# Attention weights transposed by DMA from SBUF to SBUF instead of by TensorE and ScalarE copies

**Profiler page.** The page is one execution under the profiler, slowest core; times in us unless marked ns, Lnnn a source line. Parts: engine busy times, 40 slices in busy tenths (PEclk is TensorE's granted clock), DMA queues, the critical chain, the costliest instruction groups (busy, mean ns, idle before and its releaser), DMA issues.

```text
span 2558.6 us, 42009 instructions; the slowest of 8 cores (2543.4 to 2558.6 us)
## 1 busy us (share of the span) xinstructions
PE 2180.1 (85%) x11636; PEld 1047.7 (41%) x11636; DVE 1652.9 (65%) x2236; ACT 1077.8 (42%) x1978; POOL 1125.4 (44%) x1512
## 2 busy tenths in 40 slices
PE   0799999999999999999986789788878778788774
PEld 0344444444444444444433344344434334344331
DVE  0367455755576447734359888877588888878653
ACT  1233023311342034303236766656466766656431
POOL 2132002201130002202347777776677787777564
PEclk9999999999999999999989999899999989999987
DMA  7244465456544555556441124344643324435564
GB/s 182 35 74 74 69 80 73 71 77 87 72 69 74 68 82 73 75 65 84 66 62 26 26 39 62 55 75 71 95 70 48 58 38 65 65 58 87 97 116 97
DMA packets 62092, 182.92 MB, mean 71 GB/s; under 512 B 6832, under 2 KB 9136, under 8 KB 61872
## 3 DMA queue, kind: packets, MB, share of 16 engines
q0 software_dynamic: 52080, 162.22, 43.3%
q1 hardware_dynamic: 9792, 18.02, 2.3%
HBM read 334.03 MB, written 8.39 MB: 134 GB/s over the span
## 4 chain that ended last, share of the span: by engine, by line
PE 61%; DVE 13%; issue 11%; POOL 7%; ACT 5%; DMA 2%; DVEq 1%; SPq 0%; POOLq 0%; ACTq 0%
PE ps L588 9%; PE ps L641 8%; PE ps L618 8%; PE ps L624 8%; PE ps L761 7%; PE ps L654 4%; DVE BP L1120 4%; POOL SQQ L1237 3%; PE ps L771 3%; PE ps L781 2%; PE ps L710 2%; PE ps L724 2%; POOL MISC L1316 2%; PE ps L740 2%; DVE BP L1117 2%
## 5 line engine op out<-in xcount | busy, mean ns | idle before, releaser
L1316 POOL TENSOR_TENSOR MISC<-BP 128x512 bf16<-128x512 f32 (+3 forms) x640 | 595.2, 934 | 245.1 <-DVE BP L1120 103.0
L1210 POOL DMA_DIRECT2D RING<-wts x336 | 187.2, 558 | 893.3 <-PE ps L641 223.4
L904 ACT ACTIVATE ps<-ps 128x512 f32<-128x512 f32 (+3 forms) x640 | 331.0, 526 | 149.4 <-PE ps L710 146.8
L710 PE MATMUL ps<-XK,MISC 128*128 128x512 bf16 (+3 forms) x640 | 229.7, 362 | 170.1 <-DVE BP L1120 84.1
L1120 DVE TENSOR_TENSOR_SCAN BP<-ps,BP,CST 128x512 f32<-128x512 f32 x256 | 316.5, 1268 | 28.9 <-ACT ps L904 20.4
L1237 POOL TENSOR_TENSOR SQQ<-SQQ 128x512 f32<-128x512 f32 x168 | 220.7, 1313 | 201.2 <-ACT SQQ L836 200.8
L919 ACT COPY HTO<-ps 128x1024 bf16<-128x1024 bf16 (+1 forms) x320 | 272.3, 851 | 1.2 <-PE ps L724 0.9
L761 PE MATMUL ps<-HTA,RING 128*128 128x512 bf16 x1024 | 256.1, 399 | 15.4 <-ACT SI L948 9.6
L724 PE MATMUL ps<-CST,MISC 128*128 128x128 bf16 x2176 | 236.8, 226 | 10.5 <-POOL MISC L1316 10.1
L641 PE MATMUL ps<-XK,RING 128*128 128x512 bf16 x1024 | 229.7, 387 | 11.6 <-DVE XK L1058 11.6
L1117 DVE TENSOR_TENSOR_SCAN BP<-ps,CST 128x512 f32<-128x512 f32 (+3 forms) x256 | 202.1, 810 | 41.3 <-ACT ps L904 34.0
(11 more groups left out here) (91 smaller groups left out, 3367.9 us busy)
## 6 DMA issues: line engine op xcount, KB each, us to landing
RING<-wts POOLq DMA_DIRECT2D x240, 512.0 KB, 5.8
RING<-wts POOLq DMA_DIRECT2D x96, 320.0 KB, 5.0
H<-x SPq DMA_DIRECT2D x32, 256.0 KB, 12.4
y<-H SPq DMA_DIRECT2D x32, 256.0 KB, 5.0
SQQ<-pT POOLq DMA_DIRECT2D x4, 512.0 KB, 9.9
WP<-pT POOLq DMA_DIRECT2D x8, 256.0 KB, 6.2
HTO<-bs SPq DMA_DIRECT2D x2, 512.0 KB, 13.1
WP<-wst POOLq DMA_DIRECT2D x2, 256.0 KB, 16.2
```

The source lines that it names most:

```text
L710: pe.matmul(PS[z][:, x["c0"]:], lhsT=QT[x["hd"] % 2][:, x["ii"] * 128:(x["ii"] + 1) * 128], rhs=KT3[:, x["hd"], x["j"] * 512 + x["c0"]:(x[ ...
L904: act.activation(out=z, in_=z, func=AF.Sigmoid, scale=-float(SCALE)).then_inc(*done("sn_made", u))
L1316: pool.tensor_tensor(out=AA[u % 3][:, c0:], in0=before, in1=left, op=ALU.subtract).then_inc(*done("a_made", u))
```

**Old kernel.**

| what | value |
|---|---|
| median of 3 executions | 2556.22 us (2553.45 to 2556.87) |
| the profiled execution, its own time | 2559.66 us |
| span of its slowest core (core 4) | 2558.6 us |
| busy share of the span: TensorE (PE) / VectorE (DVE) / ScalarE (ACT) / GpSimd (POOL) | 85% / 65% / 42% / 44% |
| first and last start of a scores matmul (L710) | 1312.9 us, 2470.9 us |

**Task.**

```python
def stick_breaking(q, k, v):
    # A[t,s] = sigmoid(z_ts) * prod_{s<j<t} (1 - sigmoid(z_tj))
    for i in range(S // Q_BLOCK):
        q0 = i * Q_BLOCK
        k_end = q0 + Q_BLOCK
        qb, kb, vb = q[:, q0:k_end], k[:, :k_end], v[:, :k_end]
        z = jnp.einsum('bthd,bshd->bhts', qb, kb).astype(jnp.float32) * scale
        ...
        log_beta = jnp.where(causal, jax.nn.log_sigmoid(z), -jnp.inf)
        log_1m = jnp.where(causal, jax.nn.log_sigmoid(-z), 0.0)
        suffix = lax.cumsum(log_1m, axis=3, reverse=True) - log_1m
        a = jnp.exp(log_beta + suffix).astype(vb.dtype)
        outs.append(jnp.einsum('bhts,bshd->bthd', a, vb))
    return jnp.concatenate(outs, axis=1)

def reference(...):
    ...
            qg = hn @ b_w_in[j]
            q, gate = jnp.split(qg, 2, axis=-1)
            o = stick_breaking(q, k_sh, v_sh).reshape(B, S, B_WIDTH)
            mix = (o * jax.nn.silu(gate)) @ b_w_out[j]
        h = h + mix
        h = h + jax.nn.sigmoid(h @ ple_gate_w[i]) * (p[i] @ ple_w[i])
    return rmsnorm(h, final_g)
```

**Change tried.** The four transposes of a unit on TensorE and the copies out of PSUM on ScalarE are gone. Instead GpSimd writes the weights of two units side by side into one of four buffers of 128 x 1024, and SyncE's DMA queue transposes each such pair, 256 KB, from SBUF to SBUF: 320 transfers in all, whole pairs also on the diagonal. The two PSUM banks that held the transposed weights become score banks, so that there are five, and TensorE makes the scores three ticks ahead instead of two. The values start nine ticks after the first unit of four instead of seven, read a buffer from a ring of three instead of two, and the gating of a head follows eleven ticks after instead of nine. The stores of the result, also on SyncE's queue, are put in the same list of ticks. The scratch space for the descriptors of GpSimd's own DMA queue is set to 4096.

```diff
--- before.py
+++ after.py
@@ -129,6 +129,14 @@
 B_PHASES = range(8)
 N_HEADS = 8
 OG_RING = 10
+AA_PAIRS = 4
+AT_RING = 3
+Z_RING = 5
+Z_AHEAD = 3
+KEEP_AHEAD = 1
+VALUES_AT = 9
+GATE_AT = 11
+HEAD_END = GATE_AT - 3
 
 
 
...
@@ -415,7 +423,7 @@
 
 
 def program(C, widx):
-    nc = bass.Bass("TRN2", target_bir_lowering=False)
+    nc = bass.Bass("TRN2", target_bir_lowering=False, dynamic_dma_scratch_size=4096)
     es = ExitStack()
     C.begin(nc)
     done, at = C.done, C.at
@@ -439,7 +447,8 @@
     XK = sb("XK", [128, 16384], BF16)
     GV = sb("GV", [128, 16384], BF16)
     HTA = sb("HTA", [128, 8192], BF16)
-    HTO = sb("HTO", [128, 9216], BF16)
+    HTO = sb("HTO", [128, 8192], BF16)
+    AT_ALL = sb("AT_ALL", [128, AT_RING * 2048], BF16)
     RING = sb("RING", [128, NS * 2048], BF16)
     BP = sb("BP", [128, 4 * 513], F32)
     WP = sb("WP", [128, 1024], BF16)
@@ -487,14 +496,16 @@
     V3 = GV[:, :].rearrange("p (i f) -> p i f", f=1024)
     HTB = HT4[0]
     OG = [HTO[:, i * 512:(i + 1) * 512] for i in range(OG_RING)]
-    AT = [HTO[:, 5120:7168], HTO[:, 7168:9216]]
-    AT4 = [a.rearrange("p (k i t) -> p k i t", k=4, t=128) for a in AT]
+    AT_HALF = [[AT_ALL[:, s * 2048 + h * 1024:s * 2048 + (h + 1) * 1024].rearrange("p (c t) -> p c t", t=128) for h in range(2)]
+               for s in range(AT_RING)]
+    AT4 = [AT_ALL[:, s * 2048:(s + 1) * 2048].rearrange("p (i k t) -> p i k t", i=4, t=128) for s in range(AT_RING)]
     PTB = WP[:, :].rearrange("p (k t) -> p k t", t=512)
     P3 = BP[:, :].rearrange("p (i s) -> p i s", s=513)
     SIG, SIGE = SI[:, 0:512], SI[:, 512:1024]
     QT = [MISC[:, 0:512], MISC[:, 512:1024]]
     SG = [MISC[:, 1024 + i * 512:1024 + (i + 1) * 512] for i in range(3)]
-    AA = [MISC[:, 2560 + i * 512:2560 + (i + 1) * 512] for i in range(3)]
+    AA_PAIR = [HTO[:, 5120 + i * 1024:6144 + i * 1024] for i in range(3)] + [MISC[:, 3072:4096]]
+    AA = [AA_PAIR[i // 2][:, i % 2 * 512:(i % 2 + 1) * 512] for i in range(2 * AA_PAIRS)]
 
     SCALE = 1.0 / np.sqrt(128.0)
     units = attention_units()
@@ -506,6 +517,10 @@
     wplan = weight_plan(ticks, widx)
     slot_of = {w["key"]: w["slot"] for w in wplan}
     bank = {}
+
+    def at_sem(m):
+
+        return f"at{m // 2 % AT_RING}_{m % 2}"
 
     def cols(n):
 
@@ -701,7 +716,7 @@
         def scores(u):
 
             x = units[u]
-            z = u % 3
+            z = u % Z_RING
             take(z)
             if x["first"] and x["ii"] == 0:
                 pe.wait_ge(*at("q_made", x["b"], x["hd"]))
@@ -712,38 +727,26 @@
                 .then_inc(*done("z_acc", u))
             free[z] = at("p_made", u)
 
-        def turn_weights(u):
-
-            x = units[u]
-            tb = 3 + (u // 2) % 2
-            if u % 2 == 0:
-                take(tb)
-            pe.wait_ge(*at("a_made", u))
-            pv = PS[tb][:, :].bitcast(BF16).rearrange("p (i k t) -> p i k t", i=2, t=128)
-            for kb in range(x["c0"] // 128, 4):
-                i_ = pe.transpose(out=pv[:, u % 2, kb, :], in_=AA[u % 3][:, kb * 128:(kb + 1) * 128], identity=IDENT)
-                if kb == 3:
-                    i_.then_inc(*done("a_turned", u))
-            if u % 2 == 1:
-                free[tb] = at("at_made", u // 2)
-
         def values(n, kbs):
 
             x = units[4 * n]
+            ob = 5
             if x["first"] and kbs[0] == 3:
-                take(5)
+                take(ob)
                 if n == 0:
                     pe.wait_ge(*at("vv_made", 5, 1, 7))
-            pe.wait_ge(*at("at_made", 2 * n + 1))
+            if kbs[0] == 3:
+                pe.wait_ge(*at(f"at{n % AT_RING}_0", n))
+                pe.wait_ge(*at(f"at{n % AT_RING}_1", n))
             for kb in kbs:
-                w = (kb + 1) * 128 if x["diag"] else 512
-                i_ = pe.matmul(PS[5][:, 0:w], lhsT=V3[:, x["j"] * 4 + kb, x["hd"] * 128:(x["hd"] + 1) * 128],
-                               rhs=AT[n % 2][:, kb * 512:kb * 512 + w], start=x["first"] and kb == 3,
+                ni = kb + 1 if x["diag"] else 4
+                i_ = pe.matmul(PS[ob][:, 0:ni * 128], lhsT=V3[:, x["j"] * 4 + kb, x["hd"] * 128:(x["hd"] + 1) * 128],
+                               rhs=AT4[n % AT_RING][:, 0:ni, kb, :], start=x["first"] and kb == 3,
                                stop=x["last"] and kb == 0, skip_group_check=True)
                 if kb == kbs[-1]:
                     i_.then_inc(*done("o_acc", n, kb))
             if x["last"] and kbs[-1] == 0:
-                free[5] = at("og_made", x["b"], x["hd"])
+                free[ob] = at("og_made", x["b"], x["hd"])
 
         def piece(x):
             k, b = x[0], x[1]
@@ -801,14 +804,11 @@
         for tk in ticks:
             u = tk["u"]
             if u is not None:
-                if 0 <= u + 2 < n_u:
-                    scores(u + 2)
-                if 0 <= u - 2 < n_u:
-                    turn_weights(u - 2)
-                if u >= 7 and (u - 7) % 4 == 0 and (u - 7) // 4 < n_u // 4:
-                    values((u - 7) // 4, (3, 2))
-                if u >= 8 and (u - 8) % 4 == 0 and (u - 8) // 4 < n_u // 4:
-                    values((u - 8) // 4, (1, 0))
+                if 0 <= u + Z_AHEAD < n_u:
+                    scores(u + Z_AHEAD)
+                for v, kbs in ((u - VALUES_AT, (3, 2)), (u - VALUES_AT - 1, (1, 0))):
+                    if v >= 0 and v % 4 == 0 and v < n_u:
+                        values(v // 4, kbs)
             for x in tk["pieces"]:
                 piece(x)
 
@@ -900,31 +900,14 @@
 
             x = units[u]
             act.wait_ge(*at("z_acc", u))
-            z = PS[u % 3][:, x["c0"]:]
+            z = PS[u % Z_RING][:, x["c0"]:]
             act.activation(out=z, in_=z, func=AF.Sigmoid, scale=-float(SCALE)).then_inc(*done("sn_made", u))
-
-        def take_turned(m):
-
-            u = 2 * m
-            a, b = units[u], units[u + 1]
-            n = u // 4
-            if n >= 2 and m % 2 == 0:
-                act.wait_ge(*at("o_acc", n - 2, 0))
-            act.wait_ge(*at("a_turned", u + 1))
-            pv = PS[3 + m % 2][:, :].bitcast(BF16).rearrange("p (i k t) -> p k i t", i=2, t=128)
-            k0 = b["c0"] // 128
-            if b["diag"]:
-                act.copy(out=AT4[n % 2][:, k0 - 1, a["ii"], :], in_=pv[:, k0 - 1, 0, :]) \
-                    .then_inc(*done("at_made", m, "corner"))
-            act.copy(out=AT4[n % 2][:, k0:, a["ii"]:a["ii"] + 2, :], in_=pv[:, k0:, :, :]).then_inc(*done("at_made", m))
 
         for i, tk in enumerate(ticks):
             u = tk["u"]
             if u is not None:
-                if 0 <= u + 1 < n_u:
-                    keep(u + 1)
-                if u >= 4 and u % 2 == 0 and (u - 4) // 2 < n_u // 2:
-                    take_turned((u - 4) // 2)
+                if 0 <= u + KEEP_AHEAD < n_u:
+                    keep(u + KEEP_AHEAD)
             for x in (ticks[i - 1]["pieces"] if i else []):
                 k, b = x[0], x[1]
                 if k == "q":
@@ -1114,14 +1097,14 @@
             if u >= 4:
                 dve.wait_ge(*at("a_made", u - 4))
             if x["first"]:
-                dve.tensor_tensor_scan(out=P3[:, ii, c0 + 1:513], data0=PS[u % 3][:, c0:], data1=MASK[:, 0:512 - c0],
+                dve.tensor_tensor_scan(out=P3[:, ii, c0 + 1:513], data0=PS[u % Z_RING][:, c0:], data1=MASK[:, 0:512 - c0],
                                        initial=1.0, op0=ALU.mult, op1=ALU.max).then_inc(*done("p_made", u))
             elif x["back"]:
-                dve.tensor_tensor_scan(out=P3[:, ii, 0:512][:, ::-1], data0=PS[u % 3][:, :], data1=MASK,
+                dve.tensor_tensor_scan(out=P3[:, ii, 0:512][:, ::-1], data0=PS[u % Z_RING][:, :], data1=MASK,
                                        initial=P3[:, ii, 512:513], op0=ALU.mult, op1=ALU.bypass) \
                     .then_inc(*done("p_made", u))
             else:
-                dve.tensor_tensor_scan(out=P3[:, ii, 1:513], data0=PS[u % 3][:, :], data1=MASK,
+                dve.tensor_tensor_scan(out=P3[:, ii, 1:513], data0=PS[u % Z_RING][:, :], data1=MASK,
                                        initial=P3[:, ii, 0:1], op0=ALU.mult, op1=ALU.bypass) \
                     .then_inc(*done("p_made", u))
 
@@ -1142,8 +1125,9 @@
             if u is not None:
                 if 0 <= u < n_u:
                     remain(u)
-                if u >= 9 and (u - 9) % 4 == 0 and (u - 9) // 4 < n_u // 4 and units[u - 9]["last"]:
-                    gate_head((u - 9) // 4)
+                v = u - GATE_AT
+                if v >= 0 and v % 4 == 0 and v < n_u and units[v]["last"]:
+                    gate_head(v // 4)
             for x in (ticks[i - 1]["pieces"] if i >= 1 else []):
                 if x[0] == "out":
                     b, d = x[1], x[2]
@@ -1308,12 +1292,13 @@
             if x["diag"]:
                 pool.wait_ge(*at("one_made", u))
             pool.wait_ge(*at("p_made", u))
-            if u >= 3:
```

(51 more changed lines are left out.)

**Forecast.** No attention engine is saturated; the last hop of a ring of engines sets the time, VectorE becoming busiest (887 of 1070 us). Gains of 51 + 30, about 80 us, gave 2475 us, range 2385 to 2660.

**After the run.** Slower: a run takes 3.4% more time than it did.

The kernel is slower: 2639.01 us median (10 executions) against 2556.98 us, a ratio of 1.0339 with an interval of 1.0306 to 1.0371. The profiled execution took 2650.64 us; its slowest core, core 2, has a span of 2649.6 us.

A forecast was written before the change was run, and what follows sets the result against it.

The forecast's parts named there:

- the DMA's room: In the attention, 84 MB of transposing transfers would take about 275 us of engine time, 0.24 beside 0.37: room enough.
- about 11 us to arrive: In the attention, a pair has six ticks, about 11 us, to arrive; plain stores of this size land in 5.0 us.
- The way to the other side: Transposing transfers run one behind another; at 5.0 us each, attention takes 1600 us, kernel about 3000; chance of slower 0.35.
- the second term: In the attention, five score banks and one more unit of lead cut the scans' wait for the sigmoid: 30 us.
- The first: In the attention, transposes leaving TensorE take their 2% of the chain with them, about 51 us.

**Why the prediction was wrong.**

**The main cause.** The kernel became 82 us slower because the transposing transfers hold the DMA engines about twice as long as plain transfers of the same size (1.36 us against 0.69 us where no weight load was beside them), and contend with the weight loads that the attention needs at the same time. The DMA share in the attention rose from 0.37 to 0.88, transfers landed after 31 us at worst, TensorE waited for them 152 us in 40 stalls, and everything behind it in its order waited too. With the weight loads of the attention cut to an eighth the kernel took 2519 us, 1.6% less than before the change, and the waits fell to 10 us; with the transposing transfers cut to an eighth 2525 us; with plain copies of the same 256 KB in their place 2531 us, 1.0% less. The same cut of the weight loads in the kernel before was worth 0.1%.

The measured 2639 us lies inside the stated range of 2385 to 2660 us, but a gain of 80 us was forecast and 82 us were lost. That the range holds it is luck: the one way to a slower kernel that the prediction named, transfers that each take too long, led to about 3000 us.

**The step that failed: the DMA's room.** The prediction sized 84 MB of transposing transfers by what the same queue had needed for plain ones: about 275 us of the 16 engines' time, a share of 0.24 beside 0.37, "room enough". For plain copies that was right: they took 11.3% - 2.3% = 9.0% of 2530 us, 228 us, and the share in the attention was 0.61. The transposing transfers took 18.7% of 2520 us, about 471 us or 1.47 us each, with light weight loads beside them, and about 596 us or 1.86 us each beside the whole ones. The two forms differ in their packets: 1024 of 256 bytes for each pair with the transpose, 128 of 2048 bytes in the plain copy (besides 32 and 16 of 4 bytes). A rate read from one kind of transfer was given to another kind with packets an eighth as large; whether the packets or the transposing itself cost the time, no run separates. The Trainium skill, in "Advanced Engine Details and Errata", section "X-Bar Transpose (TRN2)", says that transposing DMAs are as fast as regular ones on this chip; by that page too, as an estimate, there would have been room. The trace disagrees: 84 MB in 471 us of all engines' time is 178 GB/s, the plain copy's 84 MB in 228 us is 368 GB/s (for transfers with no weight load beside them, 256 KB in 1.40 and 0.83 us from first to last packet, 187 and 318 GB/s).

**A mean share is not a landing time.** The prediction gave a pair about 11 us to arrive and took 5.0 us as its need, from plain stores. The median bore that out, 4.3 us. But a pair that is late stalls TensorE, which runs its list in order, so the tail sets the time. In the first 250 us of the attention, beside 18 weight loads, pairs landed in 3.1 us and no time was lost; in the next 230 us, beside 32 loads, the median was 6 us, and VectorE got 141 us of its work done in 200 instead of 160. The plain copies, with which the loss was gone, landed after 10.0 us at the latest, the transposing transfers after 31.0 us.

**The way to the other side was half right.** It named transposing transfers that cost too much, but as a queue in which each takes longer than 3.6 us, with a time near 3000 us. By themselves they land in 3.1 us, and they keep up; it is together with the loads that they do not.

**The gain was there, a third to a half as large as forecast.** The prediction expected about 80 us: 51 us from the transposes that leave the chain, and 30 us from scans that wait less with five score banks. The three runs without the loss (light weight loads, small transposing transfers, plain copies) are 1.0 to 1.6% faster than the kernel before, 26 to 40 us. Of the second term about half is seen: with light weight loads, the idle time before the three groups of scans is 63 us, against 78 us before. The first has no measurement of its own, but TensorE was freed of less than the prediction assumed, which took 229 us off its 934. In the three runs TensorE's busy time over the whole execution fell from 2180 us to 2080 to 2089 us only, by 91 to 100 us. One reason is the reading of the 229 us: matmuls overlap, and the group's busy time counts the end of each run of transposes under the start of the next matmul. In the kernel before (start, us):

```profile
1602.61 0.39 PE L724 MATMUL ps<-CST,MISC 128*128 128x128 bf16 x4
1602.83 0.38 PE L710 MATMUL ps<-XK,MISC 128*128 128x512 bf16 x1
```

Four transposes show as 0.39 us, but the next matmul starts 0.22 us after them. Counted in this way from start to start, the transposes held TensorE about 160 us in the attention. The other reason is that the remaining matmuls became slower: with small transposing transfers the granted clock in the attention was 0.87 instead of 0.95, and a projection's matmul went from 399 to 421 ns. The scores also still wait for scans to free a bank, 155 us instead of 170, with five banks instead of three. Between 1350 and 1550 us VectorE was busy 174 of the 200 us before, and 178 with light weight loads, so little was won there. How much each of these took from the gain was not separated by a run.

**The clock is not the cause of the loss.** The granted clock in the attention fell from 0.95 to 0.84 in the changed kernel, but it was 0.86 to 0.87 in the three runs that were faster than the kernel before. It also fell at one of the stalls: after 3.77 us of waiting, eight matmuls took 3.62 us at a granted clock of 0.50 (1.2 GHz), where eight of the same kind had taken 1.89 us at 1.00 (2.4 GHz). How much of the 82 us came by this way was not measured.

**What to carry to other kernels.**

Before work is moved to the DMA engines, size it by rows of the same form of transfer, compare the packets if only another form is at hand, and look at the stretch in which the other transfers of the kernel are densest, not at the mean. Where an engine takes its work in a fixed order, the latest landing counts and not the median. Work that leaves a busy engine can return less than its busy time: here matmuls overlapped, so that 229 us of transposes held TensorE only about 160 us, and the remaining matmuls became slower.

**What the runs showed of the hardware.**

- A transfer of 256 KB from SBUF to SBUF took 0.71 us of all 16 DMA engines as a plain copy (144 packets, beside whole weight loads), and with the transpose (1056 packets) 1.47 us beside light weight loads and 1.86 us beside whole ones. With no packet of a weight load beside it, it was 0.69 us and 1.36 us.
- Issuing it held SyncE's queue 1.23 us with the transpose and 0.46 us without; for 32 KB with the transpose it was still 1.09 us. One issue took 17.7 us, from 2388.6 to 2406.3 us in the changed kernel, a stretch with a DMA share of 1.10:

```profile
L1357 SPq DMA_TRANSPOSE AT_ALL<-HTO x240: 1231/1233/6712, 1320.9 to 2561.4; - x120
L1357 SPq DMA_TRANSPOSE AT_ALL<-MISC x80: 1231/1233/17658, 1330.0 to 2562.8; - x80
```

(ns of one, least, median and most, in the changed kernel.)
